# Encoder layer on one core: order of an attention step on TensorE, and a router that takes two tiles at a time

## The chip, the cores and the metric

One NeuronCore of a Trainium2 chip runs the whole program. The metric is device time in microseconds (us), lower is better; the median of three runs of the kernel before is 3141.5 us (3141.08 to 3141.54).

## What is computed

One layer is applied to two groups of 1024 tokens, width 1024, float32 throughout:

```
x  = LN(x)
q, k, v, u = x @ w_in                      # 8 query heads, 2 key/value heads of 64, pooling part of 512
q, k = rotary(rms_norm(q)), rotary(rms_norm(k))
a  = softmax(q k^T / 8) v                  # full attention over the 1024 tokens of a group
m  = window means of u (2, 4, 8, 16), minus u, @ w_pool, * pool_scale
h  = LN1(alpha * x + [a, m] @ w_out)
aff = softmax(h @ w_router)                # 16 experts; each takes its 128 best tokens of a group
y  = LN2(alpha * h + sum over experts of gate * SwiGLU_e(h))
```

Products on TensorE use float32r operands, split in two: a "high" half (the value rounded to float32r by a copy) and a "low" half (the value minus the high half). A product of two split operands is three matmuls, one with a single split operand two.

## The kernel before

The work goes through five stages, one behind the other: A (first LN and w_in), B (attention and pooling), C (w_out, LN1, router), D (top 128 of each expert) and E (experts and LN2). Every engine has its own instruction list; semaphores order them. The change touches B and C, two instructions at the very front and the passage from B to C.

**Stage B.** There are four slots (group times key/value head) of 32 steps; a step t is one query head and 128 queries. On TensorE (`stage_b`, L790 and after) a step issues, in this order: `scores` of step t+2 (L722, L723, four products of 512 columns into one of two PSUM buffers `ps_s`); at some steps `through_m` (L708, four transposes into `ps_m` that turn the next head's queries or the next slot's keys; queries at t = 4, 5, 12, 13, 20, 21, 28, 29 of a slot, keys at 7, 9, 23, 25, `before_step`); `transposes` of step t (L804, eight float32 transposes of `prob` into `ps_t[0]` and `ps_t[1]`); on even steps `add_halves` (L826, two transposes into `ps_m`); `values` (L816, eight products of 256 columns); on odd steps of every other group of eight `back` (L835, two transposes into `ps_m`; t = 13 to 19 and 29 to 31 of a slot, and 1 and 3 of the next). `values(b, part)` belongs to a pair of steps: part 0 runs at t = 2b+2 and multiplies key tiles 0 to 3 of steps 2b and 2b+1, part 1 runs at t = 2b+3 and takes tiles 4 to 7. Before part 0 it waits for all four low halves of both steps (L810).

ScalarE, per step: on even steps the copy `o_hl` of finished values (L1202); the copy of what `through_m` turned (`from_m`, L1100, L1103); `hi(t)`, two copies of 512 columns from `ps_t` to `pt_h` (L1191); `exp` of step t+2 (L1111); the copy of what `back` turned (L1224, `mix_at`). VectorE, per step: `row_max` of step t+2 (L1460); `lo(t, 0)`, which writes the low half `pt_l` of the first four key tiles (L1516); on even steps `scaled` (L1521, L1524), which reads `add_halves` out of `ps_m` and frees it; `lo(t, 1)`; on even steps `added` (L1531). GpSimd turns the pooling windows at its own pace. `transposes(t)` waits for `exp(t)`, and its half r for `lo(t-1, r)`, because the PSUM tile is the same. `ps_m` is one buffer: each user waits until the last one's result was copied out.

At steps 30 to 35 of the last slot the weights of w_out are fetched, multiplied by `w_pool` where needed (L786) and split on ScalarE and VectorE (L1175, L1500) in the order `WO_ORDER`; the first tile of stage C waits for each of them in turn.

**Stage C.** Sixteen tiles of 128 tokens. For tile i TensorE issues 24 products of 512 columns (L877, first half of the columns), the router product of tile i-2 (L894: eight float32 products with `ht` as stationary operand and 16 moving columns), 24 more products, and the eight transposes of the normalised rows of tile i-1 (L886). ScalarE copies the transposed tile to `ht` (L1251) and the logits out of PSUM (L1245). VectorE adds the residual, makes the statistics and scales (L1583 to L1597), then splits the next tile's input (L1506, L1508). GpSimd scales the result for the output buffer (L1874).

## Time and profile before

| what | value |
| --- | --- |
| median of 3 runs | 3141.5 us |
| the profiled execution: its own time, its span | 3141.07 us, 3139.2 us |
| mean granted TensorE clock | 0.989 |
| TensorE busy | 3055.8 us, 97% |
| VectorE, ScalarE, GpSimd busy | 1831.0, 1438.3, 418.8 us |
| share of the chain that ended last: TensorE | 86% |
| the same, by line | L989 45%, L1027 22%, L877 6%, L816 3%, L804 3% |

"Busy" is the union of an engine's instruction times. The chain is followed back from the last instruction, at each step to what released it. In a timeline row the first number is the start in us from the start of the span, the second the length; in brackets stands how long the engine had been idle, and what ended that. Matmuls are pipelined, so that the next one starts before the row's length is over: the distance between starts is what a matmul costs.

### The profile page before, as it was taken

Reading aid. Unit: us, or ns where it says so; the run is one execution under the profiler, and the core shown is the slowest. Engines: PE = TensorE matmul, PEld = TensorE weight load, DVE = VectorE, ACT = ScalarE, POOL = GpSimd, SP = SyncE. Lnnn points to the kernel's source line nnn. Section 1 sums busy time; section 2 is a strip of 40 time slices with the busy share of each in tenths; the row PEclk is TensorE's granted clock in tenths of the full one; section 3 lists DMA queues with packets and bytes.
Section 4 is the critical chain, followed back from the end, with each engine's and each line's share of the span. In section 5 each row is a group of like instructions: output and inputs, shape, how many; then the busy total and the mean of one; then the engine's idle time right before and its main releaser. Section 6 shows DMA issues by size and latency. Waiting matters only on the chain.

```text
span 3139.2 us, 42936 instructions
## 1 busy us (share of the span) xinstructions
PE 3055.8 (97%) x15768; PEld 2587.3 (82%) x15768; DVE 1831.0 (58%) x1948; ACT 1438.3 (46%) x1805; POOL 418.8 (13%) x373
## 2 busy tenths in 40 slices
PE   8999999999949999999999999999999999999998
PEld 7998999878838888888888888888888888888886
DVE  6546999976664454555545455454555545454478
ACT  3226888851114444444444444444444444444466
POOL 2544232301130001000000000000010000100000
PEclk9999999999969999999999999999999999999999
DMA  6331100122255666565665656566565656656586
GB/s 215 125 107 57 35 11 29 55 82 114 114 171 167 196 204 214 182 214 179 214 200 198 210 180 214 187 214 205 189 209 186 214 182 209 211 186 214 182 275 240
DMA packets 371362, 532.57 MB, mean 170 GB/s; under 512 B 36560, under 2 KB 311760, under 8 KB 371280
## 3 DMA queue, kind: packets, MB, share of 16 engines
q1 hardware_dynamic: 356400, 488.46, 46.0%
q0 software_dynamic: 10656, 38.80, 4.7%
q10 hardware_dynamic: 4224, 4.19, 0.4%
q8 instruction: 53, 0.87, 0.1%
q14 instruction: 29, 0.24, 0.0%
HBM read 470.58 MB, written 60.82 MB: 169 GB/s over the span
## 4 chain that ended last, share of the span: by engine, by line
PE 86%; issue 4%; DVE 4%; POOLq 2%; POOL 1%; DVEq 1%; ACT 1%; DMA 0%; ACTq 0%
PE ps_gu L989 45%; PE ps_y L1027 22%; PE ps_o L877 6%; PE ps_pv L816 3%; PE ps_t L804 3%; PE ps_x L1003 2%; PE ps_s L723 1%; PE ps_s L722 1%; DVE nmax L1460 1%; POOLq L1803 1%; PE ps_x L966 1%; POOLq L1795 1%; PE ps_l L894 1%; POOL qkv L1809 1%; POOL rot L1798 0%
## 5 line engine op out<-in xcount | busy, mean ns | idle before, releaser
L1635 DVE TENSOR_TENSOR w_l<-w_raw,w_h 128x2048 fp32r<-128x2048 f32 x380 | 871.2, 2293 | 768.8 <-ACT w_h L1284 768.8
L1284 ACT ACTIVATE w_h<-w_raw 128x2048 fp32r<-128x2048 f32 x384 | 734.3, 1912 | 588.0 <-PE ps_gu L989 370.7
L989 PE MATMUL ps_gu<-w_h,x_h 128*128 128x512 f32 x2048 | 808.1, 395 | 0.0
L989 PE MATMUL ps_gu<-w_h,x_l 128*128 128x512 f32 x2048 | 798.3, 390 | 0.0
L989 PE MATMUL ps_gu<-w_l,x_h 128*128 128x512 f32 x2048 | 797.7, 390 | 0.0
L989 PEld LDWEIGHTS ps_gu<-w_h,x_l 128*128 128x128 f32 x2048 | 384.4, 188 | 81.6
L989 PEld LDWEIGHTS ps_gu<-w_h,x_h 128*128 128x128 f32 x2048 | 384.8, 188 | 76.7
L989 PEld LDWEIGHTS ps_gu<-w_l,x_h 128*128 128x128 f32 x2048 | 385.0, 188 | 76.4
L1027 PE MATMUL ps_y<-w_h,hh 128*128 128x512 f32 x1024 | 322.9, 396 | 0.0
L1027 PE MATMUL ps_y<-w_l,hh 128*128 128x512 f32 x1024 | 316.6, 390 | 0.0
L1027 PE MATMUL ps_y<-w_h,hl 128*128 128x512 f32 x1024 | 315.8, 390 | 0.0
L1360 ACT ACTIVATE sg<-ps_gu 128x256 f32<-128x256 f32 x256 | 98.6, 386 | 398.6 <-PE ps_gu L989 398.5
L1904 POOL TENSOR_TENSOR idx_s<-idx_e,no_shift 128x2 uint32<-128x2 uint32 x15 | 4.3, 289 | 1799.0 <-ACT ysb L1381 1799.0
L1027 PEld LDWEIGHTS ps_y<-w_h,hl 128*128 128x128 f32 x1024 | 192.2, 188 | 41.4
L1027 PEld LDWEIGHTS ps_y<-w_l,hh 128*128 128x128 f32 x1024 | 192.2, 188 | 41.3
L1027 PEld LDWEIGHTS ps_y<-w_h,hh 128*128 128x128 f32 x1024 | 186.6, 188 | 34.2
L1717 DVE TENSOR_TENSOR hf<-sg,ps_gu 128x256 f32<-128x256 f32 x256 | 106.0, 416 | 150.8 <-ACT sg L1360 150.8
L1516 DVE TENSOR_TENSOR pt_l<-ps_t,pt_h 128x512 fp32r<-128x512 f32 x256 | 169.1, 682 | 8.4 <-ACT pt_h L1191 8.2
L1460 DVE TENSOR_REDUCE nmax<-ps_s 128x1 f32<-128x1024 f32 x128 | 156.1, 1220 | 19.0 <-PE ps_s L723 13.8
L1191 ACT ACTIVATE pt_h<-ps_t 128x512 fp32r<-128x512 f32 x256 | 139.5, 598 | 37.6 <-PE ps_t L804 35.7
L1111 ACT ACTIVATE prob<-ps_s,nmax 128x1024 f32<-128x1024 f32 x128 | 143.8, 1123 | 5.1 <-DVE nmax L1460 3.6
L804 PE MATMUL ps_t<-ident,prob 128*128 128x128 f32 x1024 | 134.9, 274 | 1.9 <-DVE pt_l L1516 1.9
(284 smaller groups left out, 3976.9 us busy)
## 6 DMA issues: line engine op xcount, KB each, us to landing
w_raw<-in_w_gate SPq DMA_DIRECT2D x256, 512.0 KB, 3.5
w_raw<-in_w_up SPq DMA_DIRECT2D x256, 512.0 KB, 4.6
w_raw<-in_w_down SPq DMA_DIRECT2D x128, 1024.0 KB, 5.0
xin<-in_x SPq DMA_DIRECT2D x16, 512.0 KB, 5.7
xln_d<-xln SPq DMA_DIRECT2D x16, 512.0 KB, 5.4
res<-xln_d SPq DMA_DIRECT2D x16, 512.0 KB, 3.2
h_d<-hid SPq DMA_DIRECT2D x16, 512.0 KB, 2.7
acc_d<-acc SPq DMA_DIRECT2D x16, 512.0 KB, 2.6
```

The costliest lines, as they stand in the source:

```text
L804: last = nc.tensor.transpose(ps_t[r][:, c, :], prob[:, t % 2, k * P:(k + 1) * P], ident[:, :])
L877: last = nc.tensor.matmul(ps_o[sl][:, cols], a[:, sl, k, :], w[:, k, cols], start=m == 0 and n == 0, stop=m == KM - 1 and n == 2)
L989: last = nc.tensor.matmul(out_gu, a[:, k, tok], w[:, kk, :], start=k == 0 and q == 0, stop=k == KD - 1 and q == 2)
L1027: last = nc.tensor.matmul(ps_y[g][:, c2 * 512:(c2 + 1) * 512], a[:, k, tok], w[:, c % RING, kk * D + c2 * 512:kk * D + (c2 + 1) * 512], st ...
L1111: nc.scalar.activation(prob[:, t % 2, :], ps_s[t % 2][:, :], ACT.Exp, bias=nmax[:, t % 2:t % 2 + 1], accum_out=rsum[:, i:i + 1]).then_inc( ...
L1191: nc.scalar.activation(pt_h[:, b % 2, 4 * r:4 * r + 4, (t % 2) * P:(t % 2 + 1) * P], ps_t[r][:, :, :], ACT.Copy).then_inc(pt_hi, 1)
L1284: nc.scalar.activation(w_h[:, c % RING, :], w_raw[:, c % RING, :], ACT.Copy).then_inc(w_hi, 1)
L1360: nc.scalar.activation(sg[:, g, :], ps_gu[n % 3][:, 0, :], ACT.Silu).then_inc(silu_done, 1)
L1460: nc.vector.reduce_max(nmax[:, t % 2:t % 2 + 1], ps_s[t % 2][:, :], axis=AX.X, negate=True).then_inc(max_ready, 1)
L1516: nc.vector.tensor_tensor(pt_l[:, b % 2, 4 * r:4 * r + 4, cols], ps_t[r][:, :, :], pt_h[:, b % 2, 4 * r:4 * r + 4, cols].bitcast(f32), ALU ...
L1635: nc.vector.tensor_tensor(w_l[:, c % RING, :], w_raw[:, c % RING, :], w_h[:, c % RING, :].bitcast(f32), ALU.subtract).then_inc(w_lo, 1)
L1717: nc.vector.tensor_tensor(hf[:, j % 2, g, :], sg[:, g, :], ps_gu[n % 3][:, 1, :], ALU.mult).then_inc(hf_ready, 1)
```

## The change

In stage B TensorE issues `values` before `transposes` of the same step instead of behind them. Part 0 of `values` waits for one low half less (all but `lo(2b+1, 1)`), part 1 waits for the last one. ScalarE's `o_hl` copy moves from the head of the even step to the step before it, between `hi` and `exp`. At the end of B one split of a w_out block moves behind the first tile's split on ScalarE and VectorE.

In stage C the router is turned round: the router weights become the stationary operand, with their high and low halves side by side (32 columns), and two tiles' transposed rows, split in two halves, stream through (16 products of 256 columns for two tiles). The result, 32 x 256, is copied to `lt_sb` and turned and summed by two small float32 products against two stacked identities (`turn_logits`). VectorE gets `ht_lo_sub`, one subtraction of 1024 columns for each tile. Tiles 14 and 15 still use the old form. Two small loads of the identity (`eye2`) are added to SyncE's queue, and the semaphore on those loads counts 80 instead of 48. `ht_l` lies in the memory of `early`, and `ht_h` in that of `ht` and a new `ht_rest`.

At the front ScalarE computes a square root of a constant before anything else. The load of `flip` and the two gains of the last LN share one semaphore.

```diff
             for dst, src in ((wr_sb[:, :, :], w_router.rearrange("(k p) e -> p k e", p=P)),
+                             (eye2[0:E, :], eye[0:E, 0:E]), (eye2[E:2 * E, :], eye[0:E, 0:E]),
                              (gain_b[:, 0, :], ln1_g), (gain_b[:, 1, :], ln1_b)):
...
                 def values(b, part):
+                    pe.wait_ge(pt_lo, 2 * (NSTEP * s + 2 * b + 1) + 1 + part)
                     if part == 0:
...
+                    pv, add, bk = after_step(t, first)
                     if t < NSTEP:
                         if t + 2 < NSTEP:
                             scores(s, t + 2, here, False, q_turn(s, first, last_s, (t + 2) // GT))
...
                         for what in before_step(t, last_s):
                             ahead = what[0] == "K" or what[1] == 0
                             through_m(turn_no(s, last_s, what), what, s + 1 if ahead else s)
+                        if pv is not None:
+                            values(pv, t % 2)
                         transposes(t)
+                    elif pv is not None:
+                        values(pv, t % 2)
                     if last_s and NSTEP - 2 <= t < NSTEP:
                         pool_weight(t - NSTEP + 2)
-                    pv, add, bk = after_step(t, first)
                     if add is not None:
                         add_halves(add)
-                    if pv is not None:
-                        values(pv, t % 2)
                     if bk is not None:
...
             def h_transposes(i, sl, start):
                 pe.wait_ge(h_ready, i + 1)
                 if not start:
-                    pe.wait_ge(ht_ready, i)
+                    pe.wait_ge(ht_lo, i)
                 for k in range(KD):
                     last = nc.tensor.transpose(ps_ht[:, k, :], hid[:, sl, k * P:(k + 1) * P], ident[:, :])
                 last.then_inc(ht_done, 1)
 
-            def router(i, start):
-                pe.wait_ge(ht_ready, i + 1)
+            def router(b, start):
+                pe.wait_ge(ht_lo, 2 * b + 2)
                 if not start:
-                    pe.wait_ge(l_ready, i)
+                    pe.wait_ge(l_ready, 2 * b)
                 for k in range(KD):
-                    last = nc.tensor.matmul(ps_l[:, 0:E], ht[:, k, :], wr_sb[:, k, :], start=k == 0, stop=k == KD - 1)
+                    for n, t in enumerate((ht_h, ht_l)):
+                        last = nc.tensor.matmul(ps_l[0:2 * E, 0:2 * P], wr_hl[:, k, :], t[:, k, :],
+                                                start=k == 0 and n == 0, stop=k == KD - 1 and n == 1)
                 last.then_inc(l_done, 1)
 
-            def stage_c(b, first):
+            def turn_logits(b):
+                pe.wait_ge(l_ready, 2 * b + 1)
+                for c in range(2):
+                    last = nc.tensor.matmul(ps_l[:, 2 * P + c * E:2 * P + (c + 1) * E], lt_sb[:, c * P:(c + 1) * P],
+                                            eye2[:, :], start=True, stop=True)
+                last.then_inc(l_done, 1)
+
+            def stage_c(b):
                 for sl in range(2):
                     i = 2 * b + sl
-                    out_proj(i, sl, 0, first, first and sl == 0)
-                    if not first:
-                        router(i - 2, first)
-                    out_proj(i, sl, 1, first, first and sl == 0)
-                    if not (first and sl == 0):
-                        h_transposes(i - 1, 1 - sl, first)
-
-            stage_c(0, True)
-
-            pe.wait_ge(c_const, 48)
-            for sl in range(2):
-                out_proj(2 + sl, sl, 0, False, False)
-                router(sl, sl == 0)
-                out_proj(2 + sl, sl, 1, False, False)
-                h_transposes(1 + sl, 1 - sl, False)
+                    out_proj(i, sl, 0, False, False)
+                    if sl:
+                        router(b - 1, False)
+                    else:
+                        turn_logits(b - 2)
+                    out_proj(i, sl, 1, False, False)
+                    h_transposes(i - 1, 1 - sl, False)
+
+            for c in range(2):
+                out_proj(0, 0, c, True, True)
+            for c in range(2):
+                out_proj(1, 1, c, True, False)
+            h_transposes(0, 0, True)
+            out_proj(2, 0, 0, False, False)
+            out_proj(2, 0, 1, False, False)
+            h_transposes(1, 1, False)
+            pe.wait_ge(wr_split, 2)
+            pe.wait_ge(c_const, 80)
+            out_proj(3, 1, 0, False, False)
+            router(0, True)
+            out_proj(3, 1, 1, False, False)
+            h_transposes(2, 0, False)
             with pe.Fori(2, TILES // 2) as b:
-                stage_c(b, False)
-            router(TILES - 2, False)
+                stage_c(b)
+            turn_logits(TILES // 2 - 2)
+            pe.wait_ge(ht_ready, TILES - 1)
+            pe.wait_ge(l_ready, TILES - 2)
+            for k in range(KD):
+                last = nc.tensor.matmul(ps_l[:, 0:E], ht[:, k, :], wr_sb[:, k, :], start=k == 0, stop=k == KD - 1)
+            last.then_inc(l_done, 1)
...
             act.wait_ge(eps_set, 1)
+            nc.scalar.activation(exp_first[:, :], eps[:, 0:1], ACT.Sqrt)
...
+                def values_out(b):
+                    act.wait_ge(pv_done, NQB * s + b + 1)
+                    nc.scalar.activation(o_hl[:, b % 2, :], ps_pv[:, 0:QB], ACT.Copy).then_inc(o_ready, 1)
+
...
                 for t in range(NSTEP + (4 if last_s else 0)):
-                    _, add, bk = after_step(t, first)
-                    if add is not None:
-                        act.wait_ge(pv_done, NQB * s + add + 1)
-                        nc.scalar.activation(o_hl[:, add % 2, :], ps_pv[:, 0:QB], ACT.Copy).then_inc(o_ready, 1)
+                    _, _, bk = after_step(t, first)
+                    _, out, _ = after_step(t + 1, first)
+                    if t >= NSTEP and out is not None:
+                        values_out(out)
                     if t == 1 and not first:
                         v_hi_copy(s, False)
                     if t < NSTEP:
                         for what in before_step(t, last_s):
                             from_m(turn_no(s, last_s, what), what, there)
                         hi(t)
+                        if out is not None:
+                            values_out(out)
                         if t + 2 < NSTEP:
                             exp(s, t + 2, False)
...
                     if last_s and t == NSTEP + 1:
                         wo_hi_copy(WO_ORDER[3])
-                        wo_hi_copy(WO_ORDER[4])
                     if last_s and t == NSTEP + 2:
                         act.wait_ge(m_ready, GROUPS * NW)
                         act.drain()
                         mix_hi(0, 0, True)
+                        wo_hi_copy(WO_ORDER[4])
 
...
+            def lt_copy(b):
+                act.wait_ge(l_done, 2 * b + 1)
+                nc.scalar.activation(lt_sb[:, :], ps_l[0:2 * E, 0:2 * P], ACT.Copy).then_inc(l_ready, 1)
+
+            def ht_copy(i, sl):
                 act.wait_ge(ht_done, i + 1)
-                if not start:
-                    act.wait_ge(l_done, i)
-                nc.scalar.activation(ht[:, :, :], ps_ht[:, :, :], ACT.Copy).then_inc(ht_ready, 1)
-
-            def stage_c(b, first, last_b):
+                nc.scalar.activation(ht_h[:, :, sl * P:(sl + 1) * P], ps_ht[:, :, :], ACT.Copy).then_inc(ht_ready, 1)
+
+            act.wait_ge(c_const, 80)
+            nc.scalar.activation(wr_hl[:, :, 0:E], wr_sb[:, :, :], ACT.Copy).then_inc(wr_split, 1)
+
+            def stage_c(b, first, last_b, early=False):
                 for sl in range(2):
                     i = 2 * b + sl
                     if not (last_b and sl == 1):
                         mix_hi(i + 1, 1 - sl, first and sl == 0)
-                    if not first:
-                        logit_copy(i - 2)
-                    if not (first and sl == 0):
-                        ht_copy(i - 1, first)
+                    if sl and not first:
+                        lt_copy(b - 1)
+                    if not sl and not early:
+                        logit_copy(b - 2)
+                    if last_b and sl:
+                        act.wait_ge(ht_done, TILES - 1)
+                        nc.scalar.activation(ht[:, :, :], ps_ht[:, :, :], ACT.Copy).then_inc(ht_ready, 1)
+                    elif not (first and sl == 0):
+                        ht_copy(i - 1, 1 - sl)
                     act.wait_ge(c_var, i + 1)
                     nc.scalar.activation(sd[:, sl, :], mv[:, sl, 1:2], ACT.Sqrt, bias=eps[:, 0:1]).then_inc(c_sd, 1)
...
-            dve.wait_ge(c_const, 48)
+            dve.wait_ge(c_const, 80)
+            dve.wait_ge(wr_split, 1)
+            nc.vector.tensor_tensor(wr_hl[:, :, E:2 * E], wr_sb[:, :, :], wr_hl[:, :, 0:E].bitcast(f32),
+                                    ALU.subtract).then_inc(wr_split, 1)
+
+            def ht_lo_sub(i, sl):
+                dve.wait_ge(ht_ready, i + 1)
+                nc.vector.tensor_tensor(ht_l[:, :, sl * P:(sl + 1) * P], ps_ht[:, :, :],
+                                        ht_h[:, :, sl * P:(sl + 1) * P].bitcast(f32), ALU.subtract).then_inc(ht_lo, 1)
...
+                    if not (first and sl == 0) and not (last_b and sl == 1):
+                        ht_lo_sub(i - 1, 1 - sl)
```

## Rows read from the trace of the kernel before

**Rows 1.** Stretches: length, busy us of PE, PEld, DVE, ACT, POOL, clock, DMA share, GB/s.

```profile
271.62:654.91 383.29, 380.27 (x2834) 346.31 (x2831) 350.24 (x560) 323.36 (x638) 124.52 (x102) 1.00 0.11 33
654.91:670.88 15.97, 12.08 (x65) 8.01 (x64) 11.24 (x18) 8.71 (x15) 0.00 (x0) 0.95 0.45 135
...
695.15:885.85 190.70, 190.70 (x1009) 162.71 (x1008) 115.06 (x138) 33.60 (x68) 30.98 (x14) 1.00 0.29 113
```

**Rows 2.** Timeline of one pair of steps of stage B, all engines.

```profile
407.15 1.03 PE L804 MATMUL ps_t<-ident,prob 128*128 128x128 f32 x8
...
407.79 1.09 ACT L1191 ACTIVATE pt_h<-ps_t 128x512 fp32r<-128x512 f32 x2 [0.22 <-PE ps_t L804]
...
408.16 0.36 PE L816 MATMUL ps_pv<-pt_h,v_odd 128*128 128x256 f32 x1
...
408.49 0.68 DVE L1516 TENSOR_TENSOR pt_l<-ps_t,pt_h 128x512 fp32r<-128x512 f32 x1
...
409.20 0.40 PE L722 MATMUL ps_s<-kt,qt_hl 128*128 128x512 f32 x1
409.32 0.43 DVE L1524 TENSOR_TENSOR at_both<-ps_m,rinv 128x256 f32<-128x256 f32 x1
...
410.12 1.04 PE L804 MATMUL ps_t<-ident,prob 128*128 128x128 f32 x8
...
410.64 1.22 DVE L1460 TENSOR_REDUCE nmax<-ps_s 128x1 f32<-128x1024 f32 x1
...
411.78 1.28 DVE L1516 TENSOR_TENSOR pt_l<-ps_t,pt_h 128x512 fp32r<-128x512 f32 x2
...
413.11 0.38 PE L804 MATMUL ps_t<-ident,prob 128*128 128x128 f32 x2
```

**Rows 3.** Timeline at the start of stage B, where transposes waited for a low half.

```profile
267.54 1.28 DVE L1516 TENSOR_TENSOR pt_l<-ps_t,pt_h 128x512 fp32r<-128x512 f32 x2
...
268.37 0.30 PE L804 MATMUL ps_t<-ident,prob 128*128 128x128 f32 x1 [1.01 <-DVE pt_l L1516]
```

**Rows 4.** Timeline where through_m follows a back, all engines.

```profile
373.82 1.11 ACT L1111 ACTIVATE prob<-ps_s,nmax 128x1024 f32<-128x1024 f32 x1 [0.21 <-DVE nmax L1460]
...
374.93 0.37 ACT L1224 ACTIVATE mix_at<-ps_m 128x256 f32<-128x256 f32 x1
...
375.19 0.38 ACT L1202 ACTIVATE o_hl<-ps_pv 128x256 f32<-128x256 f32 x1
375.45 0.51 PE L708 MATMUL ps_m<-ident_r,q_hl 128*128 128x128 f32 x4 [0.36 <-ACT mix_at L1224]
375.79 0.73 PE L804 MATMUL ps_t<-ident,prob 128*128 128x128 f32 x5
```

**Rows 5.** Who TensorE waited for in 282:660; us in total, times, longest.

```profile
PE ps_m L708 <- ACT mix_at L1224: 2.1, 7, 0.4
```

**Rows 6.** Timeline of VectorE at step 1 of slot 1.

```profile
368.69 0.68 DVE L1455 TENSOR_TENSOR v_odd<-early,v_odd 128x512 fp32r<-128x512 f32 x1
```

**Rows 7.** Timeline of stage C around one router, all engines.

```profile
753.39 1.29 DVE L1597 SCALAR_TENSOR_TENSOR hid<-hid,rs,gain_b 128x1024 f32<-128x1024 f32 x1
...
755.20 2.38 DVE L1508 TENSOR_TENSOR mx_l<-mix_pl,mx_h 128x512 fp32r<-128x512 f32 x1
...
755.98 1.85 PE L894 MATMUL ps_l<-wr_sb,ht 128*128 128x16 f32 x16
...
757.68 0.49 PE L877 MATMUL ps_o<-wo_h,mx_h 128*128 128x512 f32 x1
```

**Rows 8.** One line of stage A, all its instructions: ns min/median/max, first and last start.

```profile
L1426 DVE TENSOR_TENSOR xt_l<-ps_xt,xt_h x16: 1214/1224/1226, 13.7 to 218.6; 128x1024 fp32r<-128x1024 f32 x16
```

**Rows 9.** Timeline of the front, ScalarE.

```profile
6.17 1.28 ACT L1050 ACT_TABLE_LOAD   x1 [6.17 <-DVE mv L1408]
...
10.15 1.27 ACT L1154 ACTIVATE win_h<-early 128x1280 fp32r<-128x1280 f32 x1 [2.40 <-DMA early<-in_w_in]
```

**Rows 10.** TensorE in a stretch of 5 us: busy, granted clock, DMA share, GB/s.

```profile
670.00:675.00 5.00, 4.44 (x12) 0.50 0.02 3
```

More of the change, by code:

```diff
@@ L100, in encoder_layer @@
         W_RING = 3
+        with ExitStack() as same:
+            ht_l = alloc(same)("ht_l", [P, KD, 2 * P], f32r)
         early = sb("early", [P, max(GT * (QC + 2 * HD), W_RING * D)])
@@ L188, in encoder_layer @@
         KM = w_out.shape[0] // P
-        C_GAP, C_GAP_2 = 896, 704
-        wr_sb = sb("wr_sb", [P, KD, E])
+        C_GAP = 704
         mx_h = sb("mx_h", [P, 2, KM, P], f32r)
+        with ExitStack() as same:
+            ht_h = alloc(same)("ht_h", [P, KD, 2 * P], f32r)
         ht = sb("ht", [P, KD, P])
-        c_gap = sb("c_gap", [P, C_GAP])
+        ht_rest = sb("ht_rest", [P, KD, P])
         wo_h = sb("wo_h", [P, KM, D], f32r)
@@ L206, in encoder_layer @@
         c_const = sem("c_const")
+        wr_split, ht_lo = sem("wr_split"), sem("ht_lo")
         WO_SLOTS = W_RING + 3
@@ L1257, in stage_c @@
                         mix_hi(i + 1, 1 - sl, first and sl == 0)
-                    if not first:
-                        logit_copy(i - 2)
-                    if not (first and sl == 0):
-                        ht_copy(i - 1, first)
+                    if sl and not first:
[7 more added lines that the diff above has]
+                        ht_copy(i - 1, 1 - sl)
                     act.wait_ge(c_var, i + 1)
                     nc.scalar.activation(sd[:, sl, :], mv[:, sl, 1:2], ACT.Sqrt, bias=eps[:, 0:1]).then_inc(c_sd, 1)
-            steps(act, TILES // 2, stage_c)
-            logit_copy(TILES - 2)
+            stage_c(0, True, False, True)
+            stage_c(1, False, False, True)
+            with act.Fori(2, TILES // 2 - 1) as b:
+                stage_c(b, False, False)
+            stage_c(TILES // 2 - 1, False, True)
+            logit_copy(TILES // 2 - 2)
+            last_logit_copy(TILES - 2, TILES - 1)
             nc.scalar.activation(exp_first[:, :], eps[:, 0:1], ACT.Exp)
-            act.wait_ge(l_done, TILES - 1)
             act.wait_ge(ht_half, 1)
@@ L1555, in stage_b @@
                     if last_s and t == NSTEP + 1:
-                        for k in WO_ORDER[3:5]:
-                            wo_lo_sub(k)
+                        wo_lo_sub(WO_ORDER[3])
                     if last_s and t == NSTEP + 2:
                         mix_lo(0, 0)
+                        wo_lo_sub(WO_ORDER[4])
             for s in range(SLOTS):
@@ L1720, in stage_e @@
                     if last_e and j == 2:
-                        dve.wait_ge(f_const, 32)
+                        dve.wait_ge(f_const, 48)
                     if last_e:
```

26 lines of the change are left out of this document (16 added, 10 removed).

## The prediction

> **What bounds the kernel now.** I read the stretches first. Between the first and the last even-step values of stage B, 383.3 us, TensorE is busy 380.3, VectorE 350.2 and ScalarE 323.4 [rows 1]; in stage C TensorE is never idle in 190.7 us [rows 1]. So both stages run at TensorE's pace, and what the change does to B depends on how near the other two engines are. For that I read one pair of steps [rows 2]. From one even step's transposes (407.15) to the next (413.11) it takes 5.96. TensorE fills it: eight transposes about 0.87, four score products 0.92 to 0.95, eight values products 0.96, two transposes of add 0.2. What must be seen in the same rows is the loop that runs beside it. The transposes start at 407.15; ScalarE's first high copy starts 0.64 later (two copies take 1.09, so the first about 0.60); VectorE's low half follows at 408.49, that is 1.34 after the transposes began; and from there VectorE works without a pause through at_both (end 409.75), the second low half, at_tok, nmax (end 411.86) to lo(t+1, 0), the first half of the run that starts at 411.78 (0.68 each), so it ends at 412.46. 412.46 - 408.49 = 3.97. A TensorE instruction that waits for a low half starts 0.15 after it: the first of two at 267.54 ends at 268.22, the transposes follow at 268.37 [rows 3]. So the loop from transposes(t) to transposes(t+2) needs 1.34 + 3.97 + 0.15 = 5.46 and has 0.5 to spare in 5.96. That spare half microsecond is what the prediction is about.
>
> **The change in B.** At an even step t, values part 0 needs lo(t-1, 0), exactly what the first transposes of step t need now; leaving out lo(t-1, 1) wins nothing against that. But values now stand ahead of the transposes, so their 0.96 is inserted into the loop: values(t) 0.96, then 1.34, 3.97, 0.15 = **6.42** for a pair. The eight products are no extra work, but they no longer run beside VectorE's chain, they start it late. At odd steps the gate is passed a microsecond early (part 1 needs a half that is a step old). Over the stretch of [rows 1], 62 pairs, this gives 62 x 6.42 = 398.0. The turns that TensorE makes at even steps (0.34 each, [rows 4]) vanish in this wait.
>
> Three waits come on top. **(a) Turns at odd steps.** The turn waits for add_halves to be copied out of ps_m by at_both, 1.34 + 1.26 = 2.60 after the transposes [rows 2], and 2.75 with the gate. Before, values and scores lay between (0.87 + 0.22 + 0.96 + 0.94 = 2.99), so nothing waited; now only 2.03 of work does. The turn (0.3) and values (0.96) follow, transposes(t+1) start at 4.01, the high copy is there at 5.25, VectorE begins lo(t+1, 0) at 5.35 instead of 1.34 + 3.29 = 4.63 after the transposes. That is 0.7 a time. Odd turns: 8 in each of three slots, 3 in the last, 27 in all: +18.9. **(b) Turns behind a back** (t = 4 and 20). The back's result is copied by ScalarE behind o_hl and exp. From exp's start to that copy's end it takes 375.30 - 373.82 = 1.48, o_hl takes 0.38, and the turn starts 0.15 after the copy [rows 4]. Now these waits are short, 2.1 us in 7 by the idle times, about 0.47 each between starts [rows 4, 5]. After the change the second step's transposes start 2.99 after the first's, the high copies end at 2.99 + 0.64 + 1.09 = 4.72, o_hl (new in this place) at 5.1, the copy at 6.58, the turn at 6.73, values at 7.0, against 5.46: 1.5 each, 7 x 1.5 = +10.5. **(c)** In slots 1 to 3 the first values need v_split, which VectorE makes after lo(1, 1) (0.6 a piece, [rows 6]): 3 x 1.2 = +3.6; the transposes used to cover it. Sum 431.0, less the 383.3 of now: **+47.7**. What is queued behind the waiting values is everything on TensorE; VectorE and ScalarE then wait for TensorE, so no one else becomes late.
>
> Bounds: nothing excludes that (a) is partly absorbed, so 0 to 18.9; (b) 0 to 10.5 (0 if the copy is found early); VectorE's chain is taken at its usual length, and a chain that GpSimd blocks adds up to 1 us each, at most some 4 us in all.
>
> **End of B.** The last pair's loop costs about 6.1 instead of 3.2 between values (+2.9); in return o_hl no longer stands behind two weight copies of about 1 us, and the first tile's split stands ahead of one: -1.6 in a passage of 15.97 [rows 1]. I take +1.3, bounds -3 and +4. The clock is at 1.2 GHz in 670 to 675 after the lull [rows 10]; I leave that as it is.
>
> **The router.** Before: 16 records from 755.98 to 757.68, 1.70, and 1.85 by busy time [rows 7]; I take 1.78 a tile, 3.56 for two. After: 16 products of 256 columns at the 0.12 that a values product costs (408.16 to 409.20 is eight of them with a switch of 0.08, [rows 2]) = 1.92, and two float32 products at two records of 0.11 = 0.45. That saves 1.19 for two tiles, seven times: -8.3. The bounds are -6 (0.13 each and a wait) and -10. Its new wait is for ht_lo_sub. VectorE can start it when hid is scaled, 753.39 + 1.29 = 754.68 [rows 7]; a subtraction of 1024 columns with one operand in PSUM takes 1.22 [rows 8], so it ends at 755.9, with the gate at 756.05, and the router's place is 755.98 [rows 7]. That is within 0.1, and I count nothing. What follows on VectorE (the split for the next tile but one) is a microsecond later and is needed only 8 us on. The tail: tile 14's old router now waits for a logit copy behind sd, +0.4. C: **-7.9**.
>
> VectorE's split of the pooling half, 512 columns with both operands in SBUF, took 2.38 [rows 7] where 512 columns with one operand in PSUM take 0.68 [rows 2]. The Trainium skill, SBUF — State Buffer, section "SBUF: two separate sides", says that a VectorE instruction with two SBUF inputs and a reading GpSimd instruction exclude each other for the whole instruction. The new subtraction has one PSUM operand, and its sister in stage A keeps 1214 to 1226 ns in all 16 cases beside GpSimd [rows 8], so here rule and row leave it alone; were it blocked like its neighbour, the router would wait 1.2 seven times and the saving would be gone.
>
> **The front.** The table load stands on the path at 6.17 (1.28, [rows 9]) and goes under the wait for x. The statistics then end 1.28 earlier, but the first win_h copy starts at 10.15 on its DMA [rows 9] and does not move; between 0.46 and 1.28 is left, I take **-0.75**. The shared semaphore and the two small loads cost nothing: they are waited for with microseconds to spare.
>
> **Sum** against the profiled execution's 3141.07 (the median is 3141.5, 0.4 above): 47.7 + 1.3 - 7.9 - 0.75 = +40.3, so **3181.4 us**.
>
> **Rivals.** *The waits overlap (0.20).* Only the loop of 6.42 stands, (a) and (b) are taken up by it or are short: 398.0 + 3.6 - 383.3 = +18.3, with the rest +11: 3152. Speaks for it that each of (a) and (b) rests on two engines' order; against it that both run after the loop's own gate or shift it. *The loop is not closed (0.13): faster.* If lo(t-1, 0) were always there when scores end, B would keep TensorE's pace and only lose its 3 us of turn waits: 3141.1 - 3 - 8 - 1.6 - 0.75 = 3128. It decides at 4.99 (5.95 less 0.96) for the rest of the loop; the rows give 5.46, and the steady pairs all look like this one. That is why it is small. *The parts cancel (0.02)*: loop gains half of what I say, 3141. *The clock falls in B (0.05).* TensorE would be idle 0.45 to 1.5 a pair. Now it fell to 1.2 GHz once, after a stretch that was busy 12.1 of 16 [rows 1, 10], and twelve products then cost 0.43 instead of 0.23, 2.4 us; if that happened at each of the seven long waits and reached some 3.4 us, the time would be 3205. The Trainium skill, TensorE: Matmul & The Clock Gate, section on psum-queue depth-cycling, tells of a kernel where short idles between groups let the clock swing; no row here shows it, and the wait of 1.0 at 268 [rows 3] was followed by a granted clock of 1.00 [rows 1].
>
> **Numbers.** Forecast 0.60 at 3181; its own range is 3168 to 3192. With the overlap case the range is 3146 to 3194. 0.2%, 6.3 us, is about what a measurement can tell from no change. Faster 0.13, same 0.03, slower 0.84.
>
> **What would show it.** In the profile after: TensorE's waits in B headed by ps_pv for pt_l, some 0.45 to 0.65 in each pair, 30 us in all; pairs of 6.4 between even values, 7.1 where an odd turn lies; ps_m L708-like waits for at_both and mix_at; VectorE's share in B down from 91% to 82%; stage C's two tiles at 26.0 instead of 27.2 with no idle TensorE; ht_lo at 1.2; the first statistics' root at about 6.2. The prediction is wrong if pairs stay at 5.96 (then the low half is earlier than I think), or if the pairs with turns are no longer than the others.

## The result and the profile after

The changed kernel takes 3181.11 us (median of 4 runs, 3179.63 to 3183.09), the one before in the same measurement 3141.29: ratio 1.0127, 95% interval 1.0114 to 1.0141. The profiled execution took 3179.63, its span is 3177.8, 38.6 longer than before.

The page: each engine's busy time, shares of the chain that ended last, and VectorE's and ScalarE's groups in stage B.

```profile
PE 3061.7 (96%) x15684; PEld 2576.5 (81%) x15684; DVE 1839.3 (58%) x1963; ACT 1439.2 (45%) x1807; POOL 414.0 (13%) x373
PE 82%; DVE 6%; issue 5%; ACT 2%; POOLq 2%; POOL 1%; DVEq 1%; DMA 0%; SPq 0%; ACTq 0%
L1574 DVE TENSOR_TENSOR pt_l<-ps_t,pt_h 128x512 fp32r<-128x512 f32 x256 | 169.8, 684 | 71.4 <-ACT pt_h L1224 71.3
L1224 ACT ACTIVATE pt_h<-ps_t 128x512 fp32r<-128x512 f32 x256 | 139.2, 596 | 100.3 <-PE ps_t L813 100.3
```

The engines' work is nearly what it was (VectorE's 8.3 more is chiefly the router's 14 new low halves of 1.22, less what the splits of each next tile fell by: one of the two took 2.38 before, 1.47 to 1.56 now). In the chain TensorE's share falls from 86% to 82% and VectorE's rises from 4% to 6%. Before the low halves VectorE now sits idle for 71 us (8.4 before), waiting for a high copy, which in turn waits for transposes.

The stretches that answer to [rows 1] (length, busy us of PE, PEld, DVE, ACT, POOL, clock, DMA share, GB/s); the first runs between the same two values groups as there:

```profile
269.82:702.75 432.93, 395.44 (x2825) 346.97 (x2825) 353.72 (x559) 321.69 (x636) 125.04 (x102) 1.00 0.09 30
702.75:719.89 17.14, 14.44 (x77) 9.81 (x77) 11.44 (x21) 11.28 (x20) 0.00 (x0) 1.00 0.36 114
```

So the first stretch grew by 49.6, the passage to stage C by 1.2. VectorE was busy 91% of the stretch and is busy 82%, TensorE 99% and 91%: neither is full, which is how a closed loop looks.

The loop itself, in the timeline of two pairs of steps that answer to [rows 2] (start, length, engine, what it does, in brackets the idle time and its end). The first pair, from 411.87, is steps 10 and 11 of a slot; the turn at 416.65 belongs to step 12 and lies within the wait. The second, from 418.24, is steps 12 and 13 and has the turn of step 13 at 420.91:

```profile
411.87 1.04 PE L813 MATMUL ps_t<-ident,prob 128*128 128x128 f32 x8
412.51 1.09 ACT L1224 ACTIVATE pt_h<-ps_t 128x512 fp32r<-128x512 f32 x2 [0.72 <-PE ps_t L813]
413.14 0.69 DVE L1574 TENSOR_TENSOR pt_l<-ps_t,pt_h 128x512 fp32r<-128x512 f32 x1 [0.75 <-ACT pt_h L1224]
...
416.44 1.28 DVE L1574 TENSOR_TENSOR pt_l<-ps_t,pt_h 128x512 fp32r<-128x512 f32 x2
...
416.65 0.46 PE L717 MATMUL ps_m<-ident_r,q_hl 128*128 128x128 f32 x4
...
417.17 0.39 PE L825 MATMUL ps_pv<-pt_h,v_odd 128*128 128x256 f32 x1
...
418.24 1.04 PE L813 MATMUL ps_t<-ident,prob 128*128 128x128 f32 x8
...
420.34 0.42 DVE L1582 TENSOR_TENSOR at_both<-ps_m,rinv 128x256 f32<-128x256 f32 x1
...
420.91 0.50 PE L717 MATMUL ps_m<-ident_r,q_hl 128*128 128x128 f32 x4 [0.49 <-DVE at_both L1582]
...
423.55 1.29 DVE L1574 TENSOR_TENSOR pt_l<-ps_t,pt_h 128x512 fp32r<-128x512 f32 x2 [0.67 <-ACT pt_h L1224]
...
423.89 0.39 ACT L1229 ACTIVATE o_hl<-ps_pv 128x256 f32<-128x256 f32 x1
...
424.42 0.36 PE L825 MATMUL ps_pv<-pt_h,v_odd 128*128 128x256 f32 x1
...
425.45 0.27 PE L813 MATMUL ps_t<-ident,prob 128*128 128x128 f32 x1
```

From transposes (411.87) to the first low half 1.27; from there to the end of lo(t+1, 0) at 417.12 (the second of two starts 0.6 after the first, which is then over) 3.98; values start 0.05 later, the next transposes 1.07 after them: 6.37. The pair with an odd turn takes 7.21 (418.24 to 425.45).

Who TensorE waited for in stage B (us in total, times, longest):

```profile
PE ps_m L717 <- DVE at_both L1582: 13.4, 27, 0.5
PE ps_m L717 <- ACT mix_at L1263: 9.3, 7, 1.3
PE ps_pv L825 <- DVE pt_l L1574: 6.7, 18, 1.1
PE ps_pv L825 <- ACT o_hl L1229: 3.0, 17, 0.2
PE ps_pv L825 <- DVE v_odd L1513: 2.8, 2, 1.4
```

27 waits for at_both and 7 for mix_at are the counts of parts (a) and (b). The wait for pt_l looks small, 6.7, although every plain pair has one: a matmul's record reaches past the start of the next, and the usual 0.3 vanish behind it. Distances between starts show it (in a plain pair the values start 0.54 after the last score product, which costs 0.23), the table of waits does not.

The timeline of ScalarE at the front (as [rows 9]), then that of stage C around the new router (as [rows 7]):

```profile
0.76 1.28 ACT L1078 ACT_TABLE_LOAD   x1 [0.76 <-PEq L2052]
...
6.20 0.29 ACT L1083 ACTIVATE sd<-mv,eps 128x1 f32<-128x1 f32 x1 [3.95 <-DVE mv L1466]
10.27 1.27 ACT L1187 ACTIVATE win_h<-early 128x1280 fp32r<-128x1280 f32 x1 [3.77 <-DMA early<-in_w_in]
...
783.45 1.29 DVE L1663 SCALAR_TENSOR_TENSOR hid<-hid,rs,gain_b 128x1024 f32<-128x1024 f32 x1
784.66 1.22 DVE L1633 TENSOR_TENSOR ht_l<-ps_ht,ht_h 128x1024 fp32r<-128x1024 f32 x1
784.90 1.90 POOL L1942 TENSOR_TENSOR acc<-hid,alpha 128x1024 f32<-128x1024 f32 x1 [10.73 <-DVE hid L1663]
785.79 1.56 DVE L1564 TENSOR_TENSOR mx_l<-mix_at,mx_h 128x512 fp32r<-128x512 f32 x1
786.04 0.28 PE L906 MATMUL ps_l<-ht_h,wr_hl 128*32 128x256 f32 x1
...
787.87 0.40 PE L888 MATMUL ps_o<-wo_h,mx_h 128*128 128x512 f32 x1
```

The sixteen products take 1.83 for two tiles (786.04 to 787.87), the turn of the logits 0.54; two old routers took 3.40. `ht_l` takes 1.22 beside GpSimd, as its sister in stage A; the neighbour with both operands in SBUF takes 1.56 instead of 0.68.

### The profile page after: what moved, and what is told of

Same layout as the page of the kernel before. It is cut to its first block, busy times and chain, and to the rows that moved or that the text cites. A ratio compares the mean times of both kernels' runs of the same rounds, so it can differ in the third digit from the quotient of the medians.

```text
span 3177.8 us, 42760 instructions
## 1 busy us (share of the span) xinstructions
PE 3061.7 (96%) x15684; PEld 2576.5 (81%) x15684; DVE 1839.3 (58%) x1963; ACT 1439.2 (45%) x1807; POOL 414.0 (13%) x373
## 4 chain that ended last, share of the span: by engine, by line
PE 82%; DVE 6%; issue 5%; ACT 2%; POOLq 2%; POOL 1%; DVEq 1%; DMA 0%; SPq 0%; ACTq 0%
PE ps_gu L1021 44%; PE ps_y L1059 22%; PE ps_o L888 6%; PE ps_pv L825 3%; DVE pt_l L1574 2%; PE ps_x L1035 2%; ACT pt_h L1224 2%; PE ps_t L813 2%; DVE nmax L1518 1%; POOLq L1871 1%; PE ps_x L998 1%; POOLq L1863 1%; DVE at_both L1582 1%; POOL qkv L1877 1%; DVEq L1588 1%
## 5 line engine op out<-in xcount | busy, mean ns | idle before, releaser
L1352 ACT ACTIVATE x_h<-ps_x 128x512 fp32r<-128x512 f32 x60 | 35.9, 599 | 216.9 <-PE ps_x L998 216.9
```

## The experiments

**1. All of stage B undone.**

```diff
                         through_m(...)
-                        if pv is not None:
-                            values(pv, t % 2)
                         transposes(t)
...
                     if add is not None:
                         add_halves(add)
+                    if pv is not None:
+                        values(pv, t % 2)
```
(with the wait for all four low halves, o_hl at the head of the even step and the old order at the end of B)

> The changed kernel with all of stage B (order on TensorE, the wait of values, the place of the o_hl copy, the end of B) as before; the router turned round and the root at the front stay. Theory (a loop through VectorE's low halves, lengthened by values in B, is the whole loss; router and root gain): TensorE's pairs of steps go back to 5.95 to 6.0, and the time is 3141.3 - 0.8 - 8 = 3132 us, 3130 if the granted clock does not fall at the end of B. Rival 1 (part of the loss lies in stage C or in its new loads and waits): above 3136. Rival 2 (the router's form saves nothing, the gain seen in C is the clock's): 3138 or more.

Measured: 3132.88, ratio 0.9971 (0.996 to 0.9982). First to last transposes 392.15, before 390.54; one pair of 7.54 instead of 6.01 accounts for 1.5 of the difference of 1.6. The router and the front together win 8.7 us and the loss is all in B.

**2. Stage B alone on the kernel before** (the same lines the other way round).

> The kernel before with stage B alone changed (order, waits, o_hl's place, end of B). Theory: transposes of the first to the last step 52 us longer, end of B 2.6 shorter, no fall of the clock there worth another 2.5: 3188 to 3191 us, that is 8 to 10 above the changed kernel. Rival (the router's form delays something in B or the loss is shared with it): not above 3184.

Measured: 3191.23, ratio 1.0159 (1.0144 to 1.0175). First to last transposes 443.32. B alone gives +49.7 and, by run 1, the rest alone -8.7, together +41.0 against the +39.8 of the whole change. The 1.2 between them are of the size of TensorE's clock: in run 1 its granted clock fell at the start of stage C, worth about 1.4 (run 10), in this run and in the changed kernel it did not.

**3. o_hl back at the head of the even step**, the rest as changed.

```diff
-                    _, _, bk = after_step(t, first)
-                    _, out, _ = after_step(t + 1, first)
-                    if t >= NSTEP and out is not None:
+                    _, out, bk = after_step(t, first)
+                    if out is not None:
                         values_out(out)
...
                         hi(t)
-                        if out is not None:
-                            values_out(out)
```

> The changed kernel with ScalarE's o_hl copy at the head of the even step again, behind exp and the back's copy. Theory: values part 0 waits for o_hl as well as for the low half; now o_hl is there 5.25 after the even transposes (gate 5.4 by the low half), in its old place at 6.45 to 6.7: pairs of about 7.5 instead of 6.36, 1.15 x 52 pairs = +60, 3241 us. Rival 1 (ScalarE's new order, not values in front, makes the loss, by exp being 0.4 later): faster than 3181, near 3141 to 3160. Rival 2 (only the low halves count): 3181.

Measured: 3244.45, ratio 1.0328 (1.0312 to 1.0343). TensorE's waits for the copy up to 775 (us, times, longest), and the timeline of one of them:

```profile
PE ps_pv L825 <- ACT o_hl L1229: 71.7, 52, 2.7
```

```profile
410.98 1.12 ACT L1144 ACTIVATE prob<-ps_s,nmax 128x1024 f32<-128x1024 f32 x1
...
412.07 0.40 ACT L1229 ACTIVATE o_hl<-ps_pv 128x256 f32<-128x256 f32 x1
412.61 0.35 PE L825 MATMUL ps_pv<-pt_h,v_odd 128*128 128x256 f32 x1 [1.26 <-ACT o_hl L1229]
```

The copy that frees ps_pv comes behind exp, and values, now early in the step, wait for it. Plain pairs take 7.33 to 7.61, those with an odd turn mostly 8.3 to 8.6. So moving the copy is not decoration: it holds 63 us. The copy in its new place under TensorE's old order was not run; what it does by itself stays open. What looks like one reordering on TensorE is a pair of them on two engines.

**4. Values part 0 waits for all low halves**, as before, in the new order.

```diff
-                    pe.wait_ge(pt_lo, 2 * (NSTEP * s + 2 * b + 1) + 1 + part)
+                    pe.wait_ge(pt_lo, 2 * (NSTEP * s + 2 * b + 2))
```

> The changed kernel, but values part 0 waits for all low halves of its two steps as before, which is the next VectorE instruction, 0.60 later. Theory (the low half gates values at every even step but those behind a back's turn and the first of a slot): +0.5 to 0.6 in some 52 pairs, 3210 us. Rival (the pair's length is set by ScalarE or by the order of work on TensorE, and the low half is only the last by a little or not at all): below 3190.

Measured: 3208.88, ratio 1.0216 (1.02 to 1.0231). Plain pairs 6.95, with an odd turn 7.71, behind a back 7.85 as in the changed kernel:

```profile
PE ps_pv L825 <- DVE pt_l L1574: 37.4, 53, 1.7
```

One more low half (0.60) in the loop makes a plain pair 0.59 longer, and the pair that already waits for mix_at no longer at all. That is the loop of the prediction, moved by one known link.

**5. Even steps in the old order, odd steps in the new.**

```diff
-                        if pv is not None:
-                            values(pv, t % 2)
+                        if pv is not None and t % 2 == 1:
+                            values(pv, 1)
                         transposes(t)
...
+                    if pv is not None and t % 2 == 0:
+                        values(pv, 0)
```

> The changed kernel with even steps in the old order (transposes, add, values part 0), odd steps still values first. Theory: the loop of 6.36 through lo(t+1, 0) and values part 0 is open; a shorter one is left, since odd transposes now start at 3.95 after the even ones: their low half is there 2.17 later, 6.12 a pair; a turn behind a back is late by 1.86 instead of 1.5 because exp and the back's copy follow the later transposes; odd turns add 0.3 and no wait. Per slot 104.3 against 97.7 of the kernel before: 3156 us. Rival (values ahead of transposes costs the same at either parity): half of the loss, 3157 too, but then the even-step values must show waits for pt_l of 0.2 or more and odd turns waits for at_both; by the theory neither is there.

Measured: 3169.23, ratio 1.0089 (1.0072 to 1.0106), 13 above the expectation. The plain pair is 6.15 to 6.16 as expected, but only ten pairs are that; pairs with an odd turn take 6.49 to 6.53, those where backs run 6.58 to 6.59, with both 7.17, and the pairs behind a back's turn 8.33. The waits and one of those pairs:

```profile
PE ps_m L835 <- ACT mix_at L1265: 5.7, 22, 0.6
PE ps_m L835 <- ACT qt_hl L1138: 3.2, 7, 0.5
```

```profile
419.23 1.13 ACT L1146 ACTIVATE prob<-ps_s,nmax 128x1024 f32<-128x1024 f32 x1
...
420.32 0.40 ACT L1265 ACTIVATE mix_at<-ps_m 128x256 f32<-128x256 f32 x1
...
420.87 0.41 PE L835 MATMUL ps_m<-ident,o_hl 128*128 128x128 f32 x2 [0.25 <-ACT mix_at L1265]
```

A new wait, on a resource the expectation had not followed: add_halves comes sooner after the back, while the copy that frees ps_m still stands behind exp. The waits for pt_l at values and for at_both are gone, as the theory said. The theory of the loop holds, the sum for this variant did not.

**6. Odd steps in the old order, even steps in the new** (the same edit with the parities exchanged).

> The changed kernel with odd steps in the old order (transposes, values part 1), even steps values first. Theory: the loop through lo(t+1, 0) and values part 0 stays, 6.36 a pair; only pairs with an odd turn get shorter, 6.8 to 7.0 instead of 7.21, because values part 1 no longer stands between the late turn and the odd transposes: 0.3 x 27 = 8, 3173 us. Rival (each parity costs half): 3157.

Measured: 3188.82, ratio 1.0149 (1.0132 to 1.0166): 16 above the expectation and slower than the whole change. Timeline:

```profile
413.24 1.03 PE L813 MATMUL ps_t<-ident,prob 128*128 128x128 f32 x8
...
415.34 0.63 PE L813 MATMUL ps_t<-ident,prob 128*128 128x128 f32 x4
415.68 0.68 DVE L1576 TENSOR_TENSOR pt_l<-ps_t,pt_h 128x512 fp32r<-128x512 f32 x1
...
416.42 0.42 PEld L813 LDWEIGHTS ps_t<-ident,prob 128*128 128x128 f32 x4 [0.69 <-DVE pt_l L1576]
...
416.83 0.36 PE L825 MATMUL ps_pv<-pt_h,v_odd 128*128 128x256 f32 x1
```

The odd transposes are reached 2.1 after the even ones. Their second half overwrites the PSUM tile that lo(t, 1) still reads, and starts at 3.18. Values 0.96, scores 0.94, a turn 0.23, values 0.96 and the rest of the transposes 0.41 follow without a gap: 6.7, and the plain pairs with a turn take 6.75. The odd values in front of the odd transposes, which the change introduces, had been filling exactly this wait. Against the changed kernel the profiled execution is 9.1 longer: 4.1 in the steps, 3.0 in the passage to stage C (15.38 against 12.35, with the last values behind the last transposes again) and 1.5 in stage C, at whose start the clock fell here.

**7. The turn of an odd step behind its values.**

```diff
-                        for what in before_step(t, last_s):
-                            through_m(...)
-                        if pv is not None:
-                            values(pv, t % 2)
+                        if pv is not None and t % 2 == 1:
+                            values(pv, 1)
+                        for what in before_step(t, last_s):
+                            through_m(...)
+                        if pv is not None and t % 2 == 0:
+                            values(pv, 0)
```

> The changed kernel with the turn of an odd step issued behind values instead of ahead of them. Theory: add_halves is copied out of ps_m 2.75 after the even transposes, values end at 2.99, so the 27 waits for at_both (13.4 us) vanish, and those pairs go from 7.21 to about 6.5: 0.7 x 27 = 19, 3162 us; the pairs without a turn stay at 6.36. Rival (the odd turns' length is VectorE's or ScalarE's work, not that wait): 3181 still.

Measured: 3172.50 (3166.3 to 3176.68), ratio 1.0096 (1.0079 to 1.0113). The waits for at_both are gone and 22 of the 27 pairs with an odd turn take 6.48 to 6.50 instead of 7.21; 10 us of the expected 19 are missing. Eight pairs are longer than their neighbours, by 10.5 us together. VectorE and GpSimd in one of them:

```profile
448.84 1.91 POOL L1912 TENSOR_TENSOR win_a<-upad 128x1039 f32<-128x1039 f32 x1 [3.49 <-DMA upad<-ut_d]
...
448.90 2.00 DVE L1591 TENSOR_TENSOR at_tok<-at_both 128x128 f32<-128x128 f32 x1
```

at_tok (the addition called `added` above), 0.29 elsewhere, starts 0.06 after a GpSimd addition does and ends 0.15 after that has ended; the pair takes 8.06 instead of 6.49. To settle whether that is the cause, two more.

**8. As 7, without the arithmetic of the pooling windows** (this leaves the windows' means out; GpSimd writes zeros in their place).

```diff
-                for k in range(w + 1):
-                    ...
-                nc.gpsimd.tensor_tensor(mix_pl[...], win, upad[...], ALU.subtract).then_inc(m_ready, 1)
+                nc.gpsimd.memset(mix_pl[:, w, g * SEQ:(g + 1) * SEQ], 0.0).then_inc(m_ready, 1)
```

> The run with the odd turn behind the values, with the arithmetic of the pooling windows left out (GpSimd only writes zeros in its place). That run was 10.5 us slower than 27 turns of 0.72 explain, and eight pairs in it were longer than their neighbours, by 10.2 us together; in one of them VectorE's at_tok took 2.00 us instead of 0.29 beside GpSimd's additions. Theory: VectorE's instruction with both operands in SBUF is held up by GpSimd, and the loop passes that on. Then without GpSimd's additions every at_tok takes 0.29, no pair is longer than 6.5 but those behind a back (7.85) and at the start of a slot (7.57), the first to the last transposes take 422 us and the time is 3162. Rival: the long pairs come from TensorE's clock, which fell three times for 3.4 us in that run; then they stay, and the time stays at 3172.

**9. The changed kernel without that arithmetic**, the control.

> The changed kernel with the arithmetic of the pooling windows left out, as the control. In its trace three pairs are longer than their neighbours, by 0.7, 0.5 and 0.3. Theory (at_tok held up by GpSimd): they go, 3181.1 - 1.5 = 3179.6. Rival: 3181.1. Should leaving the windows out win much more than that here, the run beside it is read against this one and not against the changed kernel.

Measured: 3159.40 (3157.96 to 3160.12), 3162 expected, and 3180.10 (3178.69 to 3180.76), 3179.6 expected; ratios 1.0054 (1.0038 to 1.007) and 1.012 (1.0104 to 1.0136). All of at_tok in run 8, the row of its times:

```profile
L1591 DVE TENSOR_TENSOR at_tok<-at_both x64: 291/292/295, 280.4 to 697.0; 128x128 f32<-128x128 f32 x64
```

Its longest is 295 ns, 2005 in run 7. The pairs with an odd turn take 6.48 to 6.53, no pair is irregular, the first to the last transposes take 421.2 (422 expected) and 440.85 in run 9: 19.6 apart, 27 turns of 0.73. The clock fell at the start of stage C in both, so it takes no part in that difference.

So the missing 10 us go back to GpSimd's arithmetic: without it the steps of run 7 are 10.9 shorter. Not all of it is at_tok's own time. In the eight irregular pairs of run 7 the additions are 8.5 longer; the other 2.0 lie in the pairs from 453.75 and from 623.88 to 640.45, where TensorE's clock was granted at 0.50 from 454.0 and from 631.5, for 3.4 us each. The pair from 453.75 is 1.62 longer with an addition only 0.18 longer. Both falls came right behind TensorE's two longest waits for a low half, 1.76 and 1.77 (ended at 452.69 and 630.88), each of which follows an addition of 2.00. Run 8 has no such wait and no fall in stage B. The two costs were not tried apart.

In the changed kernel GpSimd costs 2.05 of the 442.90 between the first and the last transposes (440.85 in run 9). The medians are only 1.0 apart; in the profiled execution of run 9 the clock fell at the start of stage C, which took 205.7 instead of 204.05.

**10. The old step order with the new order at the end of B** (run 1, with the first tile's split ahead of a weight block).

```diff
                         wo_hi_copy(WO_ORDER[3])
-                        wo_hi_copy(WO_ORDER[4])
                     if last_s and t == NSTEP + 2:
                         ...
                         mix_hi(0, 0, True)
+                        wo_hi_copy(WO_ORDER[4])
```
(and the same on VectorE)

> Steps of stage B in the old order (as in the run with all of stage B undone, 3132.9 us, whose passage from the last step's transposes to the first product of stage C takes 15.1 us), but the end of B as the change has it: the first tile's split ahead of the fourth w_out block's split. The prediction gave this reordering 1.6 us: 3131.3 us, passage 13.5. Rival one: the passage of the changed kernel is shorter (12.35 against 14.94) only because its values no longer stand behind the last transposes; then nothing changes here, 3132.9, passage 15.1. Rival two: the idle time gets short enough for TensorE's clock not to fall at the start of stage C; then another 2.5 us go, 3128.8.

Measured: 3130.03 (3129.53 to 3132.49, 5 runs), ratio 0.9964 (0.995 to 0.9978): the fastest version, 11.8 us below the kernel before and 51 below the changed one. The passage from the last transposes to the first product of C takes 13.80, 14.94 in run 1. ScalarE in run 1, then in this run:

```profile
667.16 1.06 ACT L1206 ACTIVATE wo_h<-win_b 128x1024 fp32r<-128x1024 f32 x1
668.10 0.39 ACT L1227 ACTIVATE o_hl<-ps_pv 128x256 f32<-128x256 f32 x1
668.57 0.63 ACT L1212 ACTIVATE mx_h<-mix_at 128x512 fp32r<-128x512 f32 x1
```

```profile
666.22 0.39 ACT L1227 ACTIVATE o_hl<-ps_pv 128x256 f32<-128x256 f32 x1
666.69 0.63 ACT L1212 ACTIVATE mx_h<-mix_at 128x512 fp32r<-128x512 f32 x1
...
667.75 1.04 ACT L1206 ACTIVATE wo_h<-win_b 128x1024 fp32r<-128x1024 f32 x1
```

The weight block of about 1 us no longer stands ahead of o_hl and the first tile. The rest of the 2.9 us against run 1 is one irregular pair (7.54 there, 6.56 here at most) and TensorE's clock, which in run 1 is granted at 0.66 in 670 to 675 and here at 1.00 throughout: the stage from its first to its last w_out product takes 205.5 there and 204.1 here. So the reordered splits give 1.14 where 1.6 was expected, and the second rival, that the clock does not fall, came true as well in the profiled execution.

## Why the prediction was right, and which terms were not

The forecast was 3181.4, the median 3181.1. Some of that closeness is luck: terms missed by one to three us in both senses, and within B the plain loop came out 0.06 shorter (62 x 0.06 = 3.7 less) and the odd turns 4.1 dearer. The stretches of the trace give the sum (against the span):

| part | predicted | measured |
| --- | --- | --- |
| front, to the first transposes | -0.75 | -0.76 |
| first transposes to first values | not counted | -1.04 |
| B, first to last even-step values | +47.7 | +49.6 |
| end of B, to the first product of C | +1.3 | +1.2 |
| C, first to last w_out product, and tail | -7.9 | -10.7 + 0.3 |
| sum | +40.3 | +38.6 |

**The loop** was predicted at 6.42 and measured at 6.36 (most plain pairs 6.34 to 6.36). The working above gives 1.27 + 3.98 + 0.05 + 1.07. The gate I took from one wait, 0.15, is 0.05 here, and the values take 1.07 up to the next transposes instead of 0.96. That the loop had its 5.46 already before the change shows in the kernel before, in the last pair of stage B but one, because TensorE then has no scores left to issue ahead of the next even step and comes to the low half early. The pair's transposes start at 646.60 and its low half at 647.94, and the next transposes wait for the loop:

```profile
651.23 1.28 DVE L1516 TENSOR_TENSOR pt_l<-ps_t,pt_h 128x512 fp32r<-128x512 f32 x2
...
652.05 1.16 PE L804 MATMUL ps_t<-ident,prob 128*128 128x128 f32 x8 [0.28 <-DVE pt_l L1516]
```

That is 1.34 + 3.97 + 0.14 = 5.45. Runs 4 and 5 show it is this loop: another low half in it costs 0.59 of its 0.60, and taking the even values out of it gives 6.15. Run 1 gives TensorE's pace back. This excludes the rival in which the loop is not closed.

**(a) Odd turns** were sized at 0.7 and cost 0.85 each, 27 x 0.85 = 23.0 instead of 18.9. The steps that I listed are right to 0.08: the turn starts at 2.67 (2.75 predicted), the next transposes at 4.04 (4.01), the low half at 5.31 (5.35). What I left out stands at the end: the next even values wait not for that low half, done at 424.23, but for o_hl, done at 424.28, and start at 424.42. In 24 of the 27 pairs of this kind they start 0.14 after o_hl's end and 0.18 after the low half's, in plain pairs 0.055 after the low half's. Without o_hl the pair would be 7.08 and not 7.21; and it is measured from a loop that is 0.06 shorter. Run 7 takes the wait for at_both away; runs 8 and 9 show its price, 27 x 0.73. The 0.13 left of the 0.85 is the wait for o_hl, which stays: in run 8 too the values of these pairs start 0.145 after o_hl and 0.19 after the low half. The rival that these waits overlap is excluded by the same runs.

**(b) Turns behind a back** cost 1.49 each (pairs of 7.85 against 6.36), 10.4 in all, predicted 10.5. **(c)** The starts of slots 1 to 3 cost 1.21 each, 3.6, as predicted. What remains of B: 62 x 6.36 + 23.0 + 10.4 + 3.6 = 431.3; the measured 432.9 holds 1.9 us of irregular pairs (7.92, 7.74, 7.51 and 6.75, less what their like take), which run 9 removes, and a first pair that is 0.45 shorter. I had granted GpSimd 4 us of them in the bounds and none in the sum.

**The start and end of B.** I counted that the values move behind a wait at the end and not that they come a microsecond sooner at the start: -1.04, a term that was missing. At the end +1.2 stands against +1.3; run 10 shows the reordered splits alone at 1.14, where I had said 1.6.

**The clock.** "I leave that as it is" was the wrong sentence. Before, it was granted at 0.50 in 670 to 675 [rows 10]; in the changed kernel it is 1.00 from before stage B to 930. Run 2 has stage C of the kernel before without that fall: 212.3 from first to last w_out product instead of 214.7, so it was worth 2.4. It did not fall in the changed kernel's stage B either, with 0.1 to 1.4 us of idle time in the records of nearly every pair, 0.6 in the mean. It did fall, for 3.4 us each time, in run 7's stage B (at 454.0 and 631.5) and three times in run 3's (677.2, 687.4, 766.0), each time within 1.4 us of the end of an idle time of 1.8 to 2.7. The Trainium skill, TensorE: Matmul & The Clock Gate, section on psum-queue depth-cycling, which the prediction cited, tells of idle times between groups of matmuls with which the clock swings. The changed kernel's short idle times in 63 pairs brought no fall; the longer ones of runs 3 and 7 agree with it in direction. The rival that the clock falls in B did not come true; runs 3 and 7 show that it was not far. The 3.4 us that this rival gave to one fall is in no run: those that can be priced cost 2.4 and 1.4.

**The router.** Without the clock the stretch is 8.3 shorter, as predicted (-8.3). The parts: sixteen products 1.83 (1.92 predicted), the turn 0.54 (0.45), two old routers 3.40 (3.56); two tiles take 26.17 from one turn of the logits to the next (773.59 to 799.76), predicted 26.0, 27.24 before. `ht_l` at 1.22 is what its row in stage A said. The tail's 0.3 was predicted at 0.4.

**The front.** The root's table load lies at 0.76, the first root at 6.20, and the first win_h copy stays on its DMA at 10.27: -0.76.

**What would show it.** The pairs, the shares and the two tiles came as described. The 30 us of pt_l in the table of waits did not (6.7), for the reason given above.

**The expectations that missed** were those of runs 5, 6 and 7. Each moved an instruction, and each time I had followed the loop and not the other users of the buffer (ps_m and its copy behind exp; the PSUM tile of the transposes under lo(t, 1)) or of the port. The kernel before, with values last, satisfies all of these at once. Neither half of TensorE's new order is good in itself: run 5 with one half of it loses 36 us to run 1, run 6 with the other half 56, the whole 48.

## What to carry to other kernels

Where one engine is nearly full, look for the second loop beside it and write down its length and its slack: here 5.46 against 5.96. An instruction of the full engine that is put into that loop costs its whole length less the slack, even though no work is added (here 0.96 - 0.50 = 0.46 a pair by the rows, 0.40 measured), and waits that the slack had hidden come out with it. When an instruction is moved, list all that share its buffer, and the place in the other engines' queues of the copies that free it, before giving the new order a time.

## What the runs showed that I had not expected

A VectorE addition of 128 x 128 with both operands in SBUF takes 0.29, and up to 2.4 when GpSimd adds or subtracts 1024 columns at the same time (2.00 in the row above, 2382 ns the longest in run 1). In a loop without slack that is passed on nearly whole: 1.71 more for at_tok, 1.57 more for the pair (8.06 against 6.49, run 7). Where VectorE has idle time ahead of its low half, it is absorbed: in the changed kernel the additions are 6.8 longer in all, and GpSimd costs 2.05. There VectorE idles 0.67 in a pair with an odd turn (423.55 above); an addition 0.73 longer in such a pair (342.99) lengthens nothing, one 1.56 longer (350.21) lengthens it by 0.71. Run 8 shows that it is GpSimd's doing. Subtractions with one operand in PSUM keep their 1.22 and 0.68 beside it. The Trainium skill, SBUF — State Buffer, section "SBUF: two separate sides", says that a VectorE instruction with two SBUF inputs and a GpSimd instruction that reads SBUF lock each other out for the whole instruction. This case agrees with it: the addition of 2.00 above ends 0.15 after GpSimd's. I had weighed it for stage C and not for the small addition in stage B.

TensorE's clock fell for stretches of 3.4 us, against 6.8 in the kernel before, and one of them costs about 1.4 (runs 1 and 10, 205.5 against 204.1). The same passage from B to C, 12.35 long with TensorE idle for the same waits, was followed by such a fall in runs 7, 8 and 9 and by none in the changed kernel and in runs 2 and 4; longer passages of 12.69 (run 5) and 13.80 (run 10) were followed by none. What decides between them stays open; no run here was made for it.
